# Near-token matmuls: one of 416 columns and one of 208, or three of 208 summed in the same columns

## The chip, the cores and the metric

One Trainium2 chip, all 8 cores, one program on each with its own token order and no exchange between cores. The metric is device time in microseconds of the slowest core for one execution. Cores 0 to 3 are one die, 4 to 7 the other.

## What is computed

A two-layer hybrid transformer on 16 meta tokens and 512 sequence tokens, width 1024, feed-forward width 2816, in fp32:

```python
for l in range(DEPTH):                      # 2 layers
    h = h + 0.5 * swiglu(rms_norm(h, ffn1_norm[l]), ...)
    hn = rms_norm(h, mix_norm[l])
    if l % 2 == 0:
        h = h + ab_mixer(hn, ...)           # differential + latent attention, all keys
    else:
        h = h + swa_mixer(hn, ...)          # window of 128 with sinks and meta tokens
    h = h + 0.5 * swiglu(rms_norm(h, ffn2_norm[l]), ...)
return rms_norm(h, final_norm)[:, BLOCK:]
# swiglu(x) = (silu(x @ w_gate) * (x @ w_up)) @ w_down
```

## The kernel before

**Tokens.** A core owns 64 tokens. The first feed-forward and the keys and values of the first attention need all 528 tokens ("all" stages). From the output projection of the first attention on, through the second feed-forward of layer 0 and the first of layer 1, a core needs only 208 "near" tokens: 16 meta, 128 of halo, 64 own (NEAR = 208). After the window attention only its own 64 remain. The table below gives the times of these stages.

**Three products for one.** Matmuls run on fp32r operands. To keep fp32 accuracy, each weight and each activation is split into a high and a low part: ScalarE copies a raw unit of weights (128 x 1024) into w_hi, VectorE subtracts it from the raw unit into w_lo, and activations are kept with the parts side by side as x[:, k, 0, :] and x[:, k, 1, :]. A tile of 128 output features sums w_hi·x_hi + w_hi·x_lo + w_lo·x_hi over blocks of 128 contraction rows: 8 blocks for the gate, up and output projection tiles, 11 for a tile of one half of the down projection. A unit of weights holds 8 blocks.

**The near form.** For near tokens near_tokens (L685) issues two matmuls a block. The first has w_hi as weights and both parts of x as moving data, 2 x 208 = 416 columns; high products land in columns 0 to 207 of the PSUM bank, low products in columns 208 to 415. The second has w_lo and the high part of x, 208 columns, and adds to columns 0 to 207:

```python
pe.matmul(ps[:, 0:2 * NEAR].rearrange("p (c n) -> p c n", c=2), wh, x[:, :, 0:NEAR],
          start=start, stop=False)
return pe.matmul(ps[:, 0:NEAR], wl, x[:, 0, 0:NEAR], start=False, stop=stop)
```

A finished tile is thus two halves of a bank that somebody has to add:
- Gate and up tiles: ScalarE's lo_part (L1173) copies columns 208 to 415 into gl or ul and counts part_taken; VectorE adds columns 0 to 207 to it (ga, L1551; ua, L1561). Then VectorE multiplies the gate by the norm (gn, L1554), ScalarE takes Silu (sn, L1197), VectorE multiplies by the up tile (pa, L1568), GpSimd multiplies by the norm again (pn, L2013), ScalarE and GpSimd make the high and low part of the gated feature (act_near, L1182 and L2015).
- Down and output projection tiles: VectorE makes two passes, n_sum = scale·half + h (L1590), then h = scale·other half + n_sum (L1592).
All other near tiles (queries of the first attention, keys and values of the window attention) also use near_tokens, with adds of their own.

**The order of the work** is written out by hand, one program for each engine, with semaphores between them. TensorE goes through the stages in order and, within one, through the tiles; near tiles cycle through two bank pairs of two banks each, and tile_free makes TensorE wait until VectorE has counted tile_out for the tile four (at a stage's start sometimes two) before. lo_ready counts weight units split, used counts tiles done, act_lo_ready the features ready for the down projection, xg_lo_ready the residual rows ready for the next stage. ScalarE and VectorE place the splits of later weight units between their other steps (splits.upto). The first two output projection tiles are issued in pieces between steps of the attention (first_out, L952), the other six by out_rest (L764). At the start of a stage with a norm, 14 blocks of the first two tiles are issued before the last residual row is there. SP issues all weight loads, 512 KB a unit, each when its slot has been split.

In the all stages the helper all_tokens (L675) issues six matmuls of 264 columns a block: four with w_hi, two with w_lo.

Of the kernel before, what the change touches and what calls it, by code (L numbers as in the profile page):

```python
# [21 lines left out]
ALU = mybir.AluOpType  # L22
# [3 lines left out]
P = 128  # L26
# [95 lines left out]
def plan(w):  # L122
# [4 lines left out]
    def add(kind, tiles, order=None, packed=None, **more):  # L127
        st = Stage(kind, tiles, **more)
        for t in tiles:
# [4 lines left out]
            if t.near and kind != "dn":  # L134
                at["part"] += 1
                t.part = at["part"]
# [195 lines left out]
def build(nc, x_t, w_gu, w_dn, w_ab, w_uq, w_ukv, w_abo, w_skv, w_sq, w_swo, w_gu3, w_dn3, params, row, consts,  # L332
# [12 lines left out]
    with ctx:  # L345
# [328 lines left out]
        def _(pe):  # L674
# [17 lines left out]

            def column_sums(a, rows_in, n, own_too=False):
# [37 lines left out]
            def gate_up(st):  # L731
                x = xg_near if st.near else xg
                tokens = near_tokens if st.near else all_tokens
                for n, t in enumerate(st.tiles):
# [4 lines left out]
                    for k in range(KD):  # L739
# [6 lines left out]
                        if st.near and n == 0 and k == KD - 1:  # L746
# [4 lines left out]
                            for k2 in range(KD - 1):  # L751
                                near_tokens(banks(beside), beside.units[0], k2, x[:, k2, :, :], k2 == 0, False)
# [11 lines left out]
            def out_rest(st):  # L764

                for t in st.tiles[2:]:
                    tile_free(t)
                    pe.wait_ge(lo_ready, t.units[0] + 1)
                    for k in range(KD):
                        mm = near_tokens(banks(t), t.units[0], k, o_act[:, k, :, :], k == 0, k == KD - 1)  # L770
                    mm.then_inc(used, 1)

            def down(st):
# [4 lines left out]
                for i, (d, k) in enumerate(st.order):  # L778
# [10 lines left out]
                    mm = (near_tokens if st.near else all_tokens)(  # L789
# [162 lines left out]
            def first_out(n, heads):  # L952
# [7 lines left out]
                for k in heads:  # L960

                    pe.wait_ge(*((o_lo, k + 1) if k < DH else (m_lo, k - DH + 1)))
                    mm = near_tokens(banks(t), u, k, o_act[:, k, :, :], k == 0, k == KD - 1)
# [189 lines left out]
        def _(act):  # L1153
# [24 lines left out]
            def gate_up(st):  # L1178
# [5 lines left out]
                for i in range(len(st.tiles) // 2):  # L1184
                    g, u = st.tiles[2 * i], st.tiles[2 * i + 1]
                    f = st.f0 + i
                    if st.near:
                        lo_part(g, gl)
                        if i == 0:
                            lo_part(u, ul)  # L1190
                            splits.upto(u.last_unit)
                    splits.upto(g.last_unit)
                    if st.near:
# [4 lines left out]
                        if i:  # L1198
                            lo_part(u, ul)
# [239 lines left out]
        def _(dve):  # L1439
# [96 lines left out]
            def gate_up(st):  # L1536
# [7 lines left out]
                for i in range(len(st.tiles) // 2):  # L1544
# [4 lines left out]
                    if st.near:  # L1549
                        dve.wait_ge(part_taken, g.part)  # L1550
                        dve.tensor_tensor(ga[:, :], gp[:, 0:NEAR], gl[:, :], ALU.add  # L1551
                                          ).then_inc(tile_out, 1)
                        dve.wait_ge(tile_out, g.o + 1)
                        dve.tensor_tensor(gn[:, :], ga[:, :], n_rbc[:, :], ALU.mult).then_inc(g_ready, 1)  # L1554
# [4 lines left out]
                    if st.near:  # L1559
                        dve.wait_ge(part_taken, u.part)  # L1560
                        dve.tensor_tensor(ua[:, :], up[:, 0:NEAR], ul[:, :], ALU.add  # L1561
                                          ).then_inc(tile_out, 1)
                        dve.wait_ge(tile_out, u.o + 1)
# [4 lines left out]
                        dve.tensor_tensor(pa[:, :], sn[:, :], ua[:, :], ALU.mult).then_inc(mixed, 1)  # L1568
# [14 lines left out]
            def down(st):  # L1583
                for d, t in enumerate(st.tiles):
# [3 lines left out]
                    if st.near:  # L1588
                        row_h = h[:, 0, d, 0:NEAR]
                        step(dve.scalar_tensor_tensor(out=n_sum[:, :], in0=ps[:, NEAR:2 * NEAR], scalar=st.scale,  # L1590
# [595 lines left out]
```

## Time and profile before

| | us |
|---|---|
| median of the runs | 1067.72 (1066.43 to 1069.01, 2 runs) |
| the profiled execution | 1067.36 |
| its span on the slowest core (core 5) | 1065.6 |
| all-token feed-forward | 10 to 415 |
| projections and attention | 415 to 601 |
| rest of the output projection (near) | 607 to 623 |
| four near halves, gate/up and down | 623 to 945 |
| window attention, own feed-forward | 945 to 1066 |

The stage times are starts of the first matmul of each stage on core 5, from the timeline. "PE" is TensorE's matmuls and "PEld" its weight loads; the profile lists every matmul and its load separately, with starts as recorded and ends as modelled. A matmul's listed length (0.26 us for 208 columns) is therefore not its share of the engine's time; the distance from start to start is. DVE is VectorE, ACT ScalarE, POOL GpSimd.

### The profile page before, as it was taken

The page shows a single profiled execution, that of the slowest core. Times are in us where ns is not written, and L with a number is a line of the kernel's source. Part 1 is how long each engine was busy: PE and PEld are TensorE (multiplying, and loading weights), DVE is VectorE, ACT ScalarE, POOL GpSimd, SP SyncE. Part 2 cuts the span into 40 slices and gives each one's busy share as a digit, 9 for nine tenths or more (in the row PEclk, how much of TensorE's full clock was granted, in tenths as well). Part 3 has the DMA queues.
Part 4 walks back from the last instruction along what each step waited for, and adds up shares of the span by engine and source line. Part 5 has one row for each costly group of instructions (what it writes and reads, how often), then busy time and mean ns, then how long its engine had stood idle before and what let it go on. Part 6 is the DMA issues. An engine that isn't in the chain of part 4 may idle for free.

```text
span 1065.6 us, 17886 instructions; the slowest of 8 cores (1046.6 to 1065.6 us)
## 1 busy us (share of the span) xinstructions
PE 1032.6 (97%) x7350; PEld 959.9 (90%) x7350; DVE 606.6 (57%) x914; ACT 419.6 (39%) x735; POOL 157.7 (15%) x167
## 2 busy tenths in 40 slices
PE   6999999999999999999989999999999999997998
PEld 6999999999999999999867789999999999973652
DVE  6434443234444555566665589879889879873000
ACT  5322222123232222323254466556566556643110
POOL 0002000000000123000001035314335214320000
PEclk9888888999999999999999999999999999998887
DMA  8522222323323232223300289987677768979990
GB/s 253 158 83 80 80 80 79 97 85 97 94 86 100 75 99 86 55 75 97 103 1 22 62 264 343 324 267 234 205 217 226 217 211 261 311 231 335 322 327 10
DMA packets 48321, 169.17 MB, mean 159 GB/s; under 512 B 5488, under 2 KB 7792, under 8 KB 48112
## 3 DMA queue, kind: packets, MB, share of 16 engines
q1 hardware_dynamic: 48096, 167.90, 50.9%
q8 instruction: 58, 0.95, 0.4%
q14 instruction: 23, 0.19, 0.1%
q10 hardware_dynamic: 144, 0.13, 0.0%
HBM read 167.75 MB, written 0.26 MB: 158 GB/s over the span
## 4 chain that ended last, share of the span: by engine, by line
PE 85%; issue 8%; DVE 4%; ACT 1%; DMA 1%; POOL 0%; SPq 0%; DVEq 0%; POOLq 0%; ACTq 0%
PE tile L681 44%; PE tile L689 22%; PE tile L691 10%; PE tile L971 2%; PE aux L912 1%; DVE w_lo L1457 1%; DMA x_in<-x_t 1%; PE tile L880 1%; PE aux L699 1%; PE aux L713 1%; PE aux L900 0%; DVE neg_max L1711 0%; DVE xg_near L1472 0%; PE aux L825 0%; PE aux L819 0%
## 5 line engine op out<-in xcount | busy, mean ns | idle before, releaser
L681 PE MATMUL tile<-xg,w_hi 128*128 128x264 f32 x1760 | 300.6, 295 | 10.1 <-DVE xg L1472 10.0
L681 PEld LDWEIGHTS tile<-xg,w_hi 128*128 128x128 f32 x1760 | 257.9, 202 | 10.9 <-issue 10.2
L1160 ACT ACTIVATE w_hi<-raw 128x1024 fp32r<-128x1024 f32 (+1 forms) x131 | 129.2, 987 | 315.8 <-PE tile L681 304.9
L689 PE MATMUL tile<-xg_near,w_hi 128*128 128x416 f32 x720 | 217.5, 367 | 2.0 <-DVE xg_near L1472 2.0
L691 PE MATMUL tile<-xg_near,w_lo 128*128 128x208 f32 x720 | 185.9, 258 | 0.0
L681 PE MATMUL tile<-xg,w_lo 128*128 128x264 f32 x880 | 184.8, 293 | 0.0
L1457 DVE TENSOR_TENSOR w_lo<-raw,w_hi 128x1024 fp32r<-128x1024 f32 (+1 forms) x131 | 155.2, 1185 | 28.8 <-ACT w_hi L1160 26.7
L681 PEld LDWEIGHTS tile<-xg,w_lo 128*128 128x128 f32 x880 | 144.6, 201 | 0.0
L689 PEld LDWEIGHTS tile<-xg_near,w_hi 128*128 128x128 f32 x720 | 134.9, 187 | 3.8 <-DVE xg_near L1472 3.1
L691 PEld LDWEIGHTS tile<-xg_near,w_lo 128*128 128x128 f32 x720 | 137.2, 191 | 0.0
L681 PE MATMUL tile<-act_all,w_hi 128*128 128x264 f32 x704 | 115.5, 287 | 0.0
L689 PE MATMUL tile<-act_near,w_hi 128*128 128x416 f32 x352 | 105.8, 367 | 0.0
L1457 DVE TENSOR_TENSOR w_lo<-raw_more,w_hi 128x1024 fp32r<-128x1024 f32 x72 | 97.5, 1355 | 6.9 <-ACT w_hi L1160 4.5
L681 PEld LDWEIGHTS tile<-act_all,w_hi 128*128 128x128 f32 x704 | 98.9, 193 | 0.0
L691 PE MATMUL tile<-act_near,w_lo 128*128 128x208 f32 x352 | 90.6, 257 | 0.0
L1160 ACT ACTIVATE w_hi<-raw_more 128x1024 fp32r<-128x1024 f32 x72 | 75.5, 1054 | 16.3 <-PE tile L691 16.0
L681 PE MATMUL tile<-act_all,w_lo 128*128 128x264 f32 x352 | 71.7, 286 | 0.0
L2015 POOL TENSOR_TENSOR act_near<-pn,act_near 128x208 fp32r<-128x208 f32 x44 | 60.6, 1377 | 69.5 <-ACT act_near L1182 69.5
L691 PEld LDWEIGHTS tile<-act_near,w_lo 128*128 128x128 f32 x352 | 67.1, 191 | 0.0
L689 PEld LDWEIGHTS tile<-act_near,w_hi 128*128 128x128 f32 x352 | 65.9, 187 | 0.3
L1574 DVE TENSOR_TENSOR row<-tile,rbc 128x528 f32<-128x528 f32 x21 | 14.9, 708 | 74.6 <-PE tile L681 74.6
L681 PEld LDWEIGHTS tile<-act_all,w_lo 128*128 128x128 f32 x352 | 55.3, 192 | 0.0
(288 smaller groups left out, 1208.2 us busy)
## 6 DMA issues: line engine op xcount, KB each, us to landing
raw<-w_gu SPq DMA_DIRECT2D x64, 512.0 KB, 4.2
raw_more<-w_gu SPq DMA_DIRECT2D x61, 512.0 KB, 5.7
raw_more<-w_dn SPq DMA_DIRECT2D x34, 512.0 KB, 5.1
raw<-w_dn SPq DMA_DIRECT2D x32, 512.0 KB, 4.0
raw_held<-w_gu SPq DMA_DIRECT2D x30, 512.0 KB, 7.5
raw<-w_ab SPq DMA_DIRECT2D x17, 512.0 KB, 3.8
raw_held<-w_dn SPq DMA_DIRECT2D x12, 512.0 KB, 11.7
raw<-w_abo SPq DMA_DIRECT2D x8, 512.0 KB, 3.7
```

The costliest lines, as they stand in the source:

```text
L681: mm = pe.matmul(pair[:, bank, 0:HALF_T], wt, x[:, part, bank * HALF_T:(bank + 1) * HALF_T], start=start and n == 0, stop=stop and n == 2)
L689: pe.matmul(ps[:, 0:2 * NEAR].rearrange("p (c n) -> p c n", c=2), wh, x[:, :, 0:NEAR], start=start, stop=False)
L691: return pe.matmul(ps[:, 0:NEAR], wl, x[:, 0, 0:NEAR], start=False, stop=stop)
L699: mm = pe.matmul(aux_ps[a % 2][0:width, 0, j:j + 1], r[:, t0:t0 + width], ones[:, 0:1], start=i == 0, stop=i == len(rows_in) - 1)
L713: mm = pe.matmul(aux_ps[a % 2][:, bank, col:col + width], rstd[0:width, j:j + 1].to_broadcast([width, P]), ident[0:width, 0:width], start= ...
L880: pe.matmul(cols, dq[hd][c][:, q0:q0 + nq], dk[hd][:, ks], start=True, stop=True)
L912: mm = pe.matmul(value_ps, v[0:n, j, vs], pt[hd % 2][0:n, j, :], start=j == 0, stop=j == len(KEY_TILES) - 1)
L971: mm = pe.matmul(ps[64 * half:64 * half + OWN, 0:n].rearrange("p (a b) -> p a b", a=moving.shape[1]), stationary, moving, start=start, sto ...
L1160: act.activation(hi, raw, ACT.Copy).then_inc(hi_ready, 1)
L1457: dve.tensor_tensor(lo, raw, hi, ALU.subtract).then_inc(lo_ready, 1)
L1574: dve.tensor_tensor(as_wide(u_buf), wide(up), as_wide(rbc), ALU.mult).then_inc(tile_out, 1)
L2015: pool.tensor_tensor(act_near[:, i, 1, :], pn[:, :], act_near[:, i, 0, :], ALU.subtract).then_inc(act_lo_ready, 1)
```

## The change

A new helper, near_in_place, issues three matmuls of 208 columns a block, all into columns 0 to 207: w_hi with the high part, w_hi with the low part, w_lo with the high part. It is used for the near gate, up and down tiles and for the output projection. Other near tiles keep near_tokens. With no second half of a bank, lo_part and the adds go: VectorE's product with the norm and its product with the Silu's result read the bank itself, and the residual takes one pass.

```diff
+            def near_in_place(ps, u, blk, x, start, stop):
+                wh = w_hi[u % W_SLOTS][:, blk * P:(blk + 1) * P]
+                wl = w_lo[u % W_SLOTS][:, blk * P:(blk + 1) * P]
+                for n, (wt, part) in enumerate(((wh, 0), (wh, 1), (wl, 0))):
+                    mm = pe.matmul(ps[:, 0:NEAR], wt, x[:, part, 0:NEAR], start=start and n == 0, stop=stop and n == 2)
+                return mm
...
-                tokens = near_tokens if st.near else all_tokens
+                tokens = near_in_place if st.near else all_tokens
```

ScalarE, gate and up:

```diff
-                    if st.near:
-                        lo_part(g, gl)
-                        if i == 0:
-                            lo_part(u, ul)
-                            splits.upto(u.last_unit)
+                    if st.near and i == 0:
+                        splits.upto(u.last_unit)
...
-                        if i:
-                            lo_part(u, ul)
```

VectorE, gate and up:

```diff
-                        dve.wait_ge(part_taken, g.part)
-                        dve.tensor_tensor(ga[:, :], gp[:, 0:NEAR], gl[:, :], ALU.add
-                                          ).then_inc(tile_out, 1)
+                        if i:
+                            dve.wait_ge(silu_ready, f)
+                        dve.tensor_tensor(gn[:, :], gp[:, 0:NEAR], n_rbc[:, :], ALU.mult).then_inc(tile_out, 1)
                         dve.wait_ge(tile_out, g.o + 1)
-                        dve.tensor_tensor(gn[:, :], ga[:, :], n_rbc[:, :], ALU.mult).then_inc(g_ready, 1)
+                        dve.sem_inc(g_ready, 1)
...
-                        dve.wait_ge(part_taken, u.part)
-                        dve.tensor_tensor(ua[:, :], up[:, 0:NEAR], ul[:, :], ALU.add
-                                          ).then_inc(tile_out, 1)
-                        dve.wait_ge(tile_out, u.o + 1)
                         dve.wait_ge(silu_ready, f + 1)
...
-                        dve.tensor_tensor(pa[:, :], sn[:, :], ua[:, :], ALU.mult).then_inc(mixed, 1)
+                        dve.tensor_tensor(pa[:, :], sn[:, :], up[:, 0:NEAR], ALU.mult).then_inc(tile_out, 1)
+                        dve.wait_ge(tile_out, u.o + 1)
+                        dve.sem_inc(mixed, 1)
```

VectorE, down and output projection:

```diff
-                        step(dve.scalar_tensor_tensor(out=n_sum[:, :], in0=ps[:, NEAR:2 * NEAR], scalar=st.scale,
-                                                      in1=row_h, op0=ALU.mult, op1=ALU.add))
-                        dve.scalar_tensor_tensor(out=row_h, in0=ps[:, 0:NEAR], scalar=st.scale, in1=n_sum[:, :],
+                        dve.scalar_tensor_tensor(out=row_h, in0=ps[:, 0:NEAR], scalar=st.scale, in1=row_h,
                                                  op0=ALU.mult, op1=ALU.add).then_inc(tile_out, 1)
```

The three other places that call near_tokens for these tiles (the 14 early blocks, out_rest and first_out, and down) change to near_in_place in the same way.

TensorE, three blocks of a down projection tile (tile is the bank, act_near the gated features with both parts), before:

```order
2087 L689 MATMUL tile<-act_near,w_hi_138 128x416
2088 L691 MATMUL tile<-act_near,w_lo_142 128x208
2089 L689 MATMUL tile<-act_near,w_hi_138 128x416
2090 L691 MATMUL tile<-act_near,w_lo_142 128x208
2091 L689 MATMUL tile<-act_near,w_hi_138 128x416
2092 L691 MATMUL tile<-act_near,w_lo_142 128x208
```

and the same place now:

```order
2087 L698 MATMUL tile<-act_near,w_hi_138 128x208 x2
2088 L698 MATMUL tile<-act_near,w_lo_142 128x208
2089 L698 MATMUL tile<-act_near,w_hi_138 128x208 x2
2090 L698 MATMUL tile<-act_near,w_lo_142 128x208
2091 L698 MATMUL tile<-act_near,w_hi_138 128x208 x2
2092 L698 MATMUL tile<-act_near,w_lo_142 128x208
```

The order of the blocks is the same; the matmul of 416 columns has become two of 208 with the same weights.

VectorE, one feature (a gate and an up tile) of the first near half, before (gl and ul are ScalarE's copies of the half banks, w_lo the low parts of weight units for later tiles):

```order
480 L1551 TENSOR_TENSOR ga<-tile,gl 128x208 [waits part_taken,used]
481 L1554 TENSOR_TENSOR gn<-ga,n_rbc 128x208 [waits tile_out]
482 L1457 TENSOR_TENSOR w_lo_140<-raw_held_133,w_hi_136 128x1024 [waits hi_ready]
483 L1561 TENSOR_TENSOR ua<-tile,ul 128x208 [waits part_taken,used]
484 L1568 TENSOR_TENSOR pa<-sn,ua 128x208 [waits gated,silu_ready,tile_out]
485 L1457 TENSOR_TENSOR w_lo_141<-raw_held_134,w_hi_137 128x1024 [waits hi_ready]
486 L1551 TENSOR_TENSOR ga<-tile,gl 128x208 [waits part_taken,used]
```

and now:

```order
468 L1556 TENSOR_TENSOR gn<-tile,n_rbc 128x208 [waits silu_ready,used]
469 L1460 TENSOR_TENSOR w_lo_140<-raw_held_133,w_hi_136 128x1024 [waits tile_out,hi_ready]
470 L1568 TENSOR_TENSOR pa<-sn,tile 128x208 [waits gated,silu_ready,used]
471 L1460 TENSOR_TENSOR w_lo_141<-raw_held_134,w_hi_137 128x1024 [waits tile_out,hi_ready]
472 L1556 TENSOR_TENSOR gn<-tile,n_rbc 128x208 [waits silu_ready,used]
```

The two adds are gone, the splits stand where they stood, and two steps have new waits: gn for the Silu before it, pa for the up tile itself.

VectorE, two tiles of the output projection, before (xg_near is the low part of the next stage's activations):

```order
441 L1590 SCALAR_TENSOR_TENSOR n_sum<-tile,h 128x208 [waits used]
442 L1592 SCALAR_TENSOR_TENSOR h<-tile,n_sum 128x208 [waits vec_step]
443 L1457 TENSOR_TENSOR w_lo_142<-raw_115,w_hi_138 128x1024 [waits hi_ready,tile_out]
444 L1472 SCALAR_TENSOR_TENSOR xg_near<-h,par,xg_near 128x208 [waits xg_hi_ready]
445 L1590 SCALAR_TENSOR_TENSOR n_sum<-tile,h 128x208 [waits used]
446 L1592 SCALAR_TENSOR_TENSOR h<-tile,n_sum 128x208 [waits vec_step]
447 L1457 TENSOR_TENSOR w_lo_139<-raw_112,w_hi_135 128x1024 [waits hi_ready,tile_out]
448 L1472 SCALAR_TENSOR_TENSOR xg_near<-h,par,xg_near 128x208 [waits xg_hi_ready]
```

and now:

```order
439 L1592 SCALAR_TENSOR_TENSOR h<-tile,h 128x208 [waits used]
440 L1460 TENSOR_TENSOR w_lo_142<-raw_115,w_hi_138 128x1024 [waits hi_ready,tile_out]
441 L1475 SCALAR_TENSOR_TENSOR xg_near<-h,par,xg_near 128x208 [waits xg_hi_ready]
442 L1592 SCALAR_TENSOR_TENSOR h<-tile,h 128x208 [waits used]
443 L1460 TENSOR_TENSOR w_lo_139<-raw_112,w_hi_135 128x1024 [waits hi_ready,tile_out]
444 L1475 SCALAR_TENSOR_TENSOR xg_near<-h,par,xg_near 128x208 [waits xg_hi_ready]
```

One pass a tile is gone and nothing has changed places. In all VectorE has 128 instructions fewer and ScalarE 88; the order on GpSimd and SP is the same as before.

## Rows read from the trace of the kernel before

**Rows 1.** The page, part 1: busy us, share of the span, instructions.
```profile
PE 1032.6 (97%) x7350; PEld 959.9 (90%) x7350; DVE 606.6 (57%) x914; ACT 419.6 (39%) x735; POOL 157.7 (15%) x167
```

**Rows 2.** Busy time by stretch, in a near feed-forward half.
```profile
core 5: us, PE busy (x) PEld busy (x) DVE busy (x) ACT busy (x) POOL busy (x), PEclk, DMA share, GB/s
700.00:750.00 50.00, 50.00 (x336) 49.77 (x334) 42.22 (x61) 30.39 (x57) 17.90 (x16) 1.00 0.75 232
```

**Rows 3.** Waits of TensorE's matmuls, 630 to 950 us: total, times, longest.
```profile
PE tile L689 <- DVE xg_near L1472: 0.7, 1, 0.7
```

**Rows 4.** Timeline of matmuls, near down projection: start us, us, what.
```profile
700.10 0.26 PE L691 MATMUL tile<-act_near,w_lo 128*128 128x208 f32 x1
700.20 0.37 PE L689 MATMUL tile<-act_near,w_hi 128*128 128x416 f32 x1
700.40 0.26 PE L691 MATMUL tile<-act_near,w_lo 128*128 128x208 f32 x1
...
702.21 0.26 PE L691 MATMUL tile<-act_near,w_lo 128*128 128x208 f32 x1
702.30 0.37 PE L689 MATMUL tile<-act_near,w_hi 128*128 128x416 f32 x1
```

**Rows 5.** Timeline of weight loads, the same stretch.
```profile
700.11 0.19 PEld L689 LDWEIGHTS tile<-act_near,w_hi 128*128 128x128 f32 x1
700.22 0.19 PEld L691 LDWEIGHTS tile<-act_near,w_lo 128*128 128x128 f32 x1
700.41 0.19 PEld L689 LDWEIGHTS tile<-act_near,w_hi 128*128 128x128 f32 x1
```

**Rows 6.** Busy time by stretch: the granted clock at two other places.
```profile
420.70:422.20 1.50, 1.50 (x16) 1.50 (x14) 0.00 (x0) 1.06 (x1) 0.00 (x0) 1.00 0.23 82
602.00:605.00 3.00, 3.00 (x13) 2.92 (x12) 0.00 (x0) 0.00 (x0) 0.00 (x0) 0.50 0.41 154
```

**Rows 7.** Timeline, output projection blocks at the half clock.
```profile
602.34 0.38 PE L691 MATMUL tile<-o_act,w_lo 128*128 128x208 f32 x1
602.34 0.33 PEld L689 LDWEIGHTS tile<-o_act,w_hi 128*128 128x128 f32 x1
602.51 0.59 PE L689 MATMUL tile<-o_act,w_hi 128*128 128x416 f32 x1
602.55 0.33 PEld L691 LDWEIGHTS tile<-o_act,w_lo 128*128 128x128 f32 x1
602.90 0.38 PE L691 MATMUL tile<-o_act,w_lo 128*128 128x208 f32 x1
```

**Rows 8.** Timeline of weight loads: sums of squares, matmuls of one column.
```profile
420.75 1.43 PEld L699 LDWEIGHTS aux<-con,square_sum 128*128 128x128 f32 x12
```

**Rows 9.** Timeline of weight loads, all-token stage.
```profile
250.02 0.55 PEld L681 LDWEIGHTS tile<-xg,w_hi 128*128 128x128 f32 x4
250.50 0.31 PEld L681 LDWEIGHTS tile<-xg,w_lo 128*128 128x128 f32 x2
```

**Rows 10.** Line 689 by what it reads: count, ns min/median/max, first and last start.
```profile
L689 PE MATMUL tile<-xg_near,w_hi x720: 362/367/463, 623.4 to 949.3; 128*128 128x416 f32 x180
L689 PE MATMUL tile<-act_near,w_hi x352: 362/367/371, 679.8 to 944.5; 128*128 128x416 f32 x176
L689 PE MATMUL tile<-o_act,w_hi x64: 362/367/588, 596.2 to 623.1; 128*128 128x416 f32 x64
```

**Rows 11.** Timeline, output projection and the start of the next stage; in brackets idle time.
```profile
608.30 0.46 PE L689 MATMUL tile<-o_act,w_hi 128*128 128x416 f32 x1
...
617.07 0.36 DVE L1590 SCALAR_TENSOR_TENSOR n_sum<-tile,h 128x208 f32<-128x208 f32 x1
...
617.87 1.23 DVE L1457 TENSOR_TENSOR w_lo<-raw,w_hi 128x1024 fp32r<-128x1024 f32 x1
...
619.74 0.36 DVE L1590 SCALAR_TENSOR_TENSOR n_sum<-tile,h 128x208 f32<-128x208 f32 x1
...
629.80 0.43 DVE L1472 SCALAR_TENSOR_TENSOR xg_near<-h,par,xg_near 128x208 fp32r<-128x208 f32 x1 [0.62 <-ACT xg_near L1167]
...
630.29 0.46 PE L689 MATMUL tile<-xg_near,w_hi 128*128 128x416 f32 x1 [0.67 <-DVE xg_near L1472]
```

More of the change, by code:

```diff
@@ L133, in add @@
             t.units = []
-            if t.near and kind != "dn":
+            if t.near and kind not in ("dn", "gu"):
                 at["part"] += 1
@@ L751, in gate_up @@
                             for k2 in range(KD - 1):
-                                near_tokens(banks(beside), beside.units[0], k2, x[:, k2, :, :], k2 == 0, False)
+                                near_in_place(banks(beside), beside.units[0], k2, x[:, k2, :, :], k2 == 0, False)
                             pe.wait_ge(xg_lo_ready, KD * (st.norm + 1))
@@ L769, in out_rest @@
                     for k in range(KD):
-                        mm = near_tokens(banks(t), t.units[0], k, o_act[:, k, :, :], k == 0, k == KD - 1)
+                        mm = near_in_place(banks(t), t.units[0], k, o_act[:, k, :, :], k == 0, k == KD - 1)
                     mm.then_inc(used, 1)
@@ L788, in down @@
                     x = act_near if st.near else act_all
-                    mm = (near_tokens if st.near else all_tokens)(
+                    mm = (near_in_place if st.near else all_tokens)(
                         banks(t), u, i % BLOCKS, x[:, k, :, :], k == 0, k == FH - 1)
@@ L962, in first_out @@
                     pe.wait_ge(*((o_lo, k + 1) if k < DH else (m_lo, k - DH + 1)))
-                    mm = near_tokens(banks(t), u, k, o_act[:, k, :, :], k == 0, k == KD - 1)
+                    mm = near_in_place(banks(t), u, k, o_act[:, k, :, :], k == 0, k == KD - 1)
                 if heads[-1] == KD - 1:
```

## Prediction

> **What bounds the kernel now.** I read the page's busy shares first: TensorE is busy for 97% of the span [rows 1]. Then the busy time by stretch: in a near feed-forward stretch TensorE is busy without a gap at full granted clock, while VectorE (42 of 50 us) and ScalarE (30) have room [rows 2]. The list of waits over 630 to 950 us, where the four near feed-forward halves lie, has one entry on TensorE's matmuls, 0.7 us in all [rows 3]. So the change acts on the time through the pace of TensorE's own stream; what it saves on VectorE and ScalarE is worth nothing, save where those two hold TensorE up, at the end of the output projection.
>
> "Busy" says nothing about pace, because weight loads and matmuls overlap, so the timeline comes next. One block (128 contraction rows of one tile) is today a matmul of 416 columns and one of 208. A 208 starts at 700.10, the 416 behind it at 700.20, the next 208 at 700.40; from 700.20 to 702.30 seven blocks pass, 0.300 us each [rows 4]. Every matmul has a weight load of its own [rows 5].
>
> **The price of a block.** The change sends the same 624 columns in three matmuls of 208, with three weight loads in place of two. By columns alone nothing changes; the question is whether a load still hides under 208 columns.
>
> The load that starts with the 208 at 700.11 is followed by one at 700.22, and that by one at 700.41: 0.11 and 0.19 in turn [rows 5]. Under the long matmul a load has time to spare. Under the short one the next load cannot start for 0.11, although the 416 is listed as starting after 0.09 to 0.10 [rows 4]. The load behind the 416 begins 0.02 after the 416's listed start, the one behind the 208 0.01 after: the 416 was still waiting for its own weights. So already now the short matmul occupies 0.11 and the long one 0.19.
>
> Three other stretches bear this out. At a granted clock of 0.50 [rows 6] a block takes 0.56, from 602.34 to 602.90; the loads are 0.21 apart under the short matmul, which itself gives way after 0.17, and the load behind the 416 starts 0.04 late [rows 7]. The load slows with the clock and is still the longer. In the sums of squares a matmul has one moving column, so that only the load sets the pace: twelve loads take 1.43 us, and less the last one's 0.19 (the length of one, [rows 5]) that is 1.24 over 11, 0.113 each, at full clock [rows 6, 8]. And in the all-token stage four matmuls with the same weights have four loads: the next two come 0.48 later, 0.120 a matmul of 264 columns [rows 9]. Repeated weights are loaded again, so the second matmul with the high part pays for its load too.
>
> The Trainium skill (TensorE: Matmul & The Clock Gate, section LDWEIGHTS (loading the stationary operand)) puts a load at its columns over 1.2 GHz, 107 ns for 128. The 0.11 of the load rows agrees. With that figure as the pace a block would take 0.320, and the sum below would come to an estimated 1088 us.
>
> So a matmul of 208 columns between others of 208 lasts as long as a load. Bounds from rows: 0.105 at the least (what still prints as 0.11), and 0.120 at the most, the pace of the 264-column chain, in case that is the load's pace and not the columns'. I take 0.109: the load spacing in this very stream is the nearest row, and the one-column chain's 0.113 says to stay in its upper half and not at 0.105. A block is then 3 x 0.109 = 0.327 in place of 0.300: +0.027, with ends at +0.015 and +0.060.
>
> **How many blocks.** Matmuls of 416 columns: 720 read the near tokens' activations, 352 the gated features, 64 the attention output [rows 10]. Sixteen of the 720 belong to keys and values of the window attention (two tiles of eight blocks), which keep the old form. That leaves 704 + 352 = 1056 feed-forward blocks and 64 of the output projection. Fourteen of the feed-forward blocks are issued before 630.29, while the projection's end is awaited, and are counted with it.
>
> - 1042 feed-forward blocks at +0.027: **+28.1 us** (ends +15.6 and +62.5). Nothing hides this: TensorE has no idle time there.
> - Output projection. VectorE takes 2.67 us a tile there (617.07 to 619.74), TensorE 8 x 0.300 = 2.40, so VectorE falls behind, and TensorE waits for it until 630.29 [rows 11]. The removed pass over the bank's second half is 0.36 of the 2.67; VectorE then needs 2.31 and TensorE 2.62. From 608.30 TensorE has 50 projection blocks and the 14 others: 64 x 0.327 = 20.9, and 0.1 for the first load, so it reaches 629.3. VectorE is done by then: last tile complete at 608.4 + 50 x 0.327 = 624.8, a weight split of 1.23 in front, then 0.36 for the remaining pass, taken as long as the removed one, 0.62 of waiting for ScalarE and 0.43 [rows 11], 627.4. **-1.0 us**; should VectorE still hold TensorE, 0.
> - The 14 projection blocks ahead of 608, in gaps of the attention's end: seven fall into the half-clock stretch, where a block would go from 0.56 to 3 x 0.21 = 0.63, together 0.5, and seven cost 0.2. Part hides in waits for attention outputs: **+0.4 us** (0 to 0.7).
>
> **What I cost at nothing.** Removed on ScalarE: 88 copies of a half bank. On VectorE: 88 adds and 40 passes, at 0.36 each (the pass in [rows 11]) 46 us of an engine for which TensorE does not wait here. The gate's product with the norm now waits for the Silu before it, since both use one buffer; behind it on VectorE stand two weight splits, but that Silu belongs to the feature before, two tiles or 5 us back. The up tile stays in its bank until VectorE has multiplied it by the Silu's result; TensorE wants the bank four tiles later, 9.6 us. Were that cover gone, each feature could cost TensorE about one pass, 0.4 us, 17 in all; I see nothing that would use up 9.6. GpSimd and the DMA queue keep their order, and a slower TensorE asks for weights less often.
>
> Sum: 28.1 - 1.0 + 0.4 = +27.5 us. The profiled execution took 1067.36 us (its span of 1065.6 and 1.8 around it), so 1094.9. The median of the runs shown is 1067.72, 0.36 above the profiled one: **1095 us**, 2.6% slower. A measurement of this kernel can tell about 2% (21 us) from no change.
>
> **Rivals.**
> 1. *A load costs 0.120 with its hand-over.* By the 0.17 of 208 columns at half clock, 264 columns would need 0.108 at full clock, and that chain runs at 0.120. If the load makes the difference, a block takes 0.360: +62.5 - 0.6, so 1130. Against it: loads 0.11 apart [rows 5]. Paces between 0.112 and this give 1104 to 1130.
> 2. *Columns alone decide: not slower.* If a second load can run ahead while the first waits to be used, the pace is that of the short matmul's listed starts, 0.095, a block 0.285: -15.6 - 1.0, so 1051. It decides as soon as the pace of loads falls under 0.095. With the half of 0.17, 0.085, a block is 0.255 and the time 1020. For it: the listed starts [rows 4]. Against it: the one-column chain, where nothing but loads could have run ahead, and did not [rows 8]. The Trainium skill states such a rule (same page, section Back-to-back issue gap): an isolated matmul takes its columns over 2.4 GHz plus 2.5 ns, 89 ns here; an estimated block of 0.268 and 1033 us. The 0.11 between loads speaks against it too.
> 3. *The second load of the same weights is skipped: no change.* A block then has two loads, 0.095 + 0.095 + 0.11 = 0.300, and the time is 1067. Against it: four loads for four matmuls [rows 9].
>
> **How the numbers follow.** Load-bound at 0.105 to 0.112, 1082 to 1104 us: 0.76, of which 0.06 below 1089, the 2% bound. Load-bound and dearer, up to 1130: 0.10. Columns alone: 0.08, of which 0.03 below 1046. No second load: 0.05. Dearer still by some unforeseen wait: 0.01. Slower by over 2%: 0.70 + 0.10 = 0.80. Faster by over 2%: 0.03. Between: 0.17. The range runs from 1084, just inside the first case, to 1114, into the second.
>
> **What would show it.** In the changed profile: loads 0.107 to 0.113 apart throughout a near stretch, three to a block; a block of 0.32 to 0.335; TensorE's waits from the first near tile on still within a microsecond or so; the sums of squares behind the output projection about a microsecond earlier against 608.30. Wrong would be: load spacing below 0.10, fewer loads than matmuls, or a near stretch in which TensorE waits for VectorE.

## Result and profile after

The changed kernel takes 1103.69 us (median of 11 runs); the kernel before took 1067.8 (10 runs) in the same comparison. The ratio of the comparison is 1.0354, 95% interval 1.0315 to 1.0394 (the two medians alone give 1.034): slower by 3.5%, where 2.6% was forecast. The profiled execution took 1101.45 us, its span 1099.6 on core 5. The ratios here and below leave out executions in which one die ran longer at a lower granted clock; in one set of experiments cores 4 to 7 did so with every kernel, the one before included, and only cores 0 to 3 are read there.

The page, part 1, and the busy time in the stretch of [rows 2], of the changed kernel:

```profile
PE 1067.9 (97%) x8470; PEld 997.5 (91%) x8470; DVE 549.5 (50%) x786; ACT 400.0 (36%) x647; POOL 150.6 (14%) x167
```
```profile
700.00:750.00 50.00, 50.00 (x450) 50.00 (x449) 30.51 (x37) 22.92 (x32) 11.54 (x12) 1.00 0.67 200
```

TensorE issues 1120 matmuls more, one for each block, and as many loads. VectorE falls from 42 to 31 busy us of 50 and ScalarE from 30 to 23 [rows 2], and none of it shortens anything there: TensorE was and is busy throughout, and in 50 us it now does 150 blocks in place of 168.

The timeline of weight loads in the changed kernel, at the place of [rows 5] (a row of x2 holds two loads):

```profile
700.02 0.30 PEld L698 LDWEIGHTS tile<-act_near,w_hi 128*128 128x128 f32 x2
700.24 0.19 PEld L698 LDWEIGHTS tile<-act_near,w_lo 128*128 128x128 f32 x1
700.36 0.30 PEld L698 LDWEIGHTS tile<-act_near,w_hi 128*128 128x128 f32 x2
700.58 0.19 PEld L698 LDWEIGHTS tile<-act_near,w_lo 128*128 128x128 f32 x1
...
701.36 0.19 PEld L698 LDWEIGHTS tile<-act_near,w_hi 128*128 128x128 f32 x1
```

Four blocks pass from 700.02 to 701.36, twelve loads: 1.34 / 12 = 0.112 a load, 0.335 a block. The 0.11 and 0.19 in turn of [rows 5] have become 0.11 throughout. The matmuls of the same stretch start at the same pace, 0.11 after one another:

```profile
700.12 0.38 PE L698 MATMUL tile<-act_near,w_hi 128*128 128x208 f32 x2
700.34 0.27 PE L698 MATMUL tile<-act_near,w_lo 128*128 128x208 f32 x1
700.45 0.39 PE L698 MATMUL tile<-act_near,w_hi 128*128 128x208 f32 x2
```

The count and the first and last start of the down projections' matmuls, of the changed kernel, beside the same view in [rows 10]:

```profile
L698 PE MATMUL tile<-act_near,w_hi x704: 272/274/280, 682.4 to 977.8; 128*128 128x208 f32 x176
```

From the first down block to the last are 880 blocks (352 of the down projections, 3 x 176 of the gate and up tiles between). They took 944.5 - 679.8 = 264.7 us, 0.301 each, and take 977.8 - 682.4 = 295.4, 0.336 each. At +0.0349 the 1042 blocks of the prediction's main term are 36.3 us.

The end of the output projection, which answers to [rows 11]: TensorE's timeline of the changed kernel, from the last 50 projection blocks (the second piece of the projection, below) to the sums of squares of the next stage, and the row of the kernel before at which its sums began.

```profile
605.75 0.48 PE L698 MATMUL tile<-o_act,w_hi 128*128 128x208 f32 x2
...
627.62 0.39 PE L698 MATMUL tile<-xg_near,w_hi 128*128 128x208 f32 x2
627.84 0.27 PE L698 MATMUL tile<-xg_near,w_lo 128*128 128x208 f32 x1
627.95 0.43 PE L707 MATMUL aux<-con,n_square_sum 128*128 128x1 f32 x4
```
```profile
630.99 0.18 PE L699 MATMUL aux<-con,n_square_sum 128*128 128x1 f32 x1
```

This took 630.99 - 608.30 = 22.7 us before and takes 627.95 - 605.75 = 22.2, and all eight cores of either profile agree within 0.02. TensorE no longer idles at the first tiles of the stage; the idle times in brackets of [rows 11] are gone, although its 64 blocks there are dearer.

### The profile page after: what moved, and what is told of

Its sections match the earlier page's. It is cut to its first block, busy times and chain, and to the rows that moved or that the text cites. A ratio compares the mean times of both kernels' runs of the same rounds, so it can differ in the third digit from the quotient of the medians.

```text
span 1099.6 us, 19952 instructions; the slowest of 8 cores (1081.2 to 1099.6 us)
## 1 busy us (share of the span) xinstructions
PE 1067.9 (97%) x8470; PEld 997.5 (91%) x8470; DVE 549.5 (50%) x786; ACT 400.0 (36%) x647; POOL 150.6 (14%) x167
## 4 chain that ended last, share of the span: by engine, by line
PE 88%; issue 7%; DVE 2%; ACT 1%; DMA 1%; POOL 0%; SPq 0%; DVEq 0%; POOLq 0%; ACTq 0%
PE tile L681 44%; PE tile L698 34%; PE tile L979 2%; PE tile L689 1%; PE aux L920 1%; PE tile L888 1%; PE tile L691 1%; DMA x_in<-x_t 1%; PE aux L707 1%; PE aux L721 1%; PE aux L908 0%; DVE neg_max L1711 0%; PE aux L833 0%; PE aux L827 0%; PE tile L890 0%
## 5 line engine op out<-in xcount | busy, mean ns | idle before, releaser
L681 PEld LDWEIGHTS tile<-xg,w_hi 128*128 128x128 f32 x1760 | 257.1, 201 | 10.9 <-issue 10.5
L698 PE MATMUL tile<-xg_near,w_hi 128*128 128x208 f32 x1408 | 236.5, 274 | 0.0
L698 PEld LDWEIGHTS tile<-xg_near,w_hi 128*128 128x128 f32 x1408 | 214.0, 192 | 0.0
L698 PE MATMUL tile<-xg_near,w_lo 128*128 128x208 f32 x704 | 193.0, 274 | 0.0
L1460 DVE TENSOR_TENSOR w_lo<-raw,w_hi 128x1024 fp32r<-128x1024 f32 (+1 forms) x131 | 151.4, 1156 | 41.1 <-ACT w_hi L1168 39.9
L698 PE MATMUL tile<-act_near,w_hi 128*128 128x208 f32 x704 | 118.1, 274 | 0.0
L1460 DVE TENSOR_TENSOR w_lo<-raw_more,w_hi 128x1024 fp32r<-128x1024 f32 x72 | 89.9, 1249 | 41.8 <-ACT w_hi L1168 40.9
L698 PEld LDWEIGHTS tile<-act_near,w_hi 128*128 128x128 f32 x704 | 107.0, 192 | 0.0
L698 PE MATMUL tile<-act_near,w_lo 128*128 128x208 f32 x352 | 96.6, 274 | 0.0
L1168 ACT ACTIVATE w_hi<-raw_held 128x1024 fp32r<-128x1024 f32 x36 | 37.9, 1057 | 43.0 <-PE tile L698 43.0
```

The costliest lines, as they stand in the source:

```text
L681: mm = pe.matmul(pair[:, bank, 0:HALF_T], wt, x[:, part, bank * HALF_T:(bank + 1) * HALF_T], start=start and n == 0, stop=stop and n == 2)
L698: mm = pe.matmul(ps[:, 0:NEAR], wt, x[:, part, 0:NEAR], start=start and n == 0, stop=stop and n == 2)
L1168: act.activation(hi, raw, ACT.Copy).then_inc(hi_ready, 1)
L1460: dve.tensor_tensor(lo, raw, hi, ALU.subtract).then_inc(lo_ready, 1)
```

## Experiments

The experiments ran on other chips than the comparison above. On two of them the kernel before took 1037 to 1038 us, so each kernel is compared with it on its own chip, and a time that was expected for the first chip is read as a difference. Where cores 0 to 3 alone are given, on a third chip, the kernel before had spans of 1031 to 1038 us on them. Load theory, in the expectations, is the mechanism of the prediction: a matmul occupies TensorE for its own columns or for the next weight load, whichever is longer. Blocks are measured from load to load. Beside the times two lengths are read from the timelines: the projection, from its second piece to the sums of squares, and the feed-forward, from there to the sums of squares of the window attention. The feed-forward holds the 1042 blocks; it took 318.7 us on every core of the kernel before and takes 354.8 on every core of the changed one.

### Summed in the same columns, or apart

The changed stream has two new features, a third load and three matmuls running that add into the same columns. This kernel has the first without the second; it is the kernel before with

```diff
-                pe.matmul(ps[:, 0:2 * NEAR].rearrange("p (c n) -> p c n", c=2), wh, x[:, :, 0:NEAR],
-                          start=start, stop=False)
+                pe.matmul(ps[:, 0:NEAR], wh, x[:, 0, 0:NEAR], start=start, stop=False)
+                pe.matmul(ps[:, NEAR:2 * NEAR], wh, x[:, 1, 0:NEAR], start=False, stop=stop, skip_group_check=True)
                 return pe.matmul(ps[:, 0:NEAR], wl, x[:, 0, 0:NEAR], start=False, stop=stop)
```

> The kernel before with its matmul of 416 columns cut into two of 208 that write the two halves of the bank as before; the copies of the half bank and the adds stay. Load theory: three loads of 128 columns a block, so 0.335 us a block as in the changed kernel, although no columns are summed in place; about 1105 us, with the saved VectorE and ScalarE work not there. Rival (adding twice running into the same columns is what costs): the hi-lo product now goes elsewhere, so a block falls back towards 0.300 and the time to about 1070.

It ran twice. In the profiled execution of the first run cores 0 to 3 had spans of 1070.7 to 1072.2 us against the 1031 to 1038 of the kernel before, on average 37 more, as expected (1105 against 1068). The second run was for the time:

> The kernel before with its matmul of 416 columns cut into two of 208 that write the two halves of the bank as before, once more, for a time: load theory 0.335 us a block and a ratio of 1.034 to 1.039 to the kernel before, a little more than the changed kernel's, which saves VectorE's second pass at the output projection. Rival (summing in the same columns costs): a ratio near 1.00.

1074.22 us, ratio 1.0349 (1.0332 to 1.0367). Weight loads in its timeline:

```profile
700.05 0.19 PEld L697 LDWEIGHTS tile<-xg_near,w_hi 128*128 128x128 f32 x1
700.16 0.19 PEld L698 LDWEIGHTS tile<-xg_near,w_hi 128*128 128x128 f32 x1
700.27 0.19 PEld L699 LDWEIGHTS tile<-xg_near,w_lo 128*128 128x128 f32 x1
...
701.05 0.19 PEld L697 LDWEIGHTS tile<-xg_near,w_hi 128*128 128x128 f32 x1
```

Nine loads in 1.00, 0.111 each, and the feed-forward takes 354.8 us, as in the changed kernel. The bank has its two halves again and the adds are back, and the loss is there in full: the third matmul with its load is the cause, not the columns it adds into.

### The saved work by itself

The changed kernel with the old two matmuls. Nothing adds the second half of the bank, so the product of high weights and low activations is missing from the near sums.

```diff
-                for n, (wt, part) in enumerate(((wh, 0), (wh, 1), (wl, 0))):
-                    mm = pe.matmul(ps[:, 0:NEAR], wt, x[:, part, 0:NEAR], start=start and n == 0, stop=stop and n == 2)
-                return mm
+                pe.matmul(ps[:, 0:2 * NEAR].rearrange("p (c n) -> p c n", c=2), wh, x[:, :, 0:NEAR],
+                          start=start, stop=False)
+                return pe.matmul(ps[:, 0:NEAR], wl, x[:, 0, 0:NEAR], start=False, stop=stop)
```

> The changed kernel with the old two matmuls a block (416 and 208 columns); nothing adds the second half of the bank, so the product of the high weights and the low activations is left out of the near sums. It has the change's shorter work on VectorE and ScalarE and the old TensorE stream. Load theory: 0.300 us a block, and the saved work alone is worth 1 to 3 us, at the output projection: 1064 to 1067 us. Rival (the new waits in the feed-forward cost, or the saved work is worth much more than that): over 1070, or under 1058.

> The changed kernel with the old two matmuls a block, the half bank of the high weights and low activations left out of the sums, once more, for a time: load theory 0.300 us a block, 19.9 us from the second piece of the projection to the sums of squares, and 2 to 3 us less than the kernel before, all of it there. Rival (the saved work in the feed-forward also pays): over 4 us less.

In the first run cores 0 to 3 had spans of 1028 to 1034 us against 1031 to 1038, on average 2.7 less. In the second, two runs took 1033.75 and 1034.57 against a median of 1038.07, 3.5 to 4.3 less; two runs give no interval. In the profile of the second the projection's second piece starts at 592.45 and the sums of squares at 612.34:

```profile
592.45 0.45 PE L697 MATMUL tile<-o_act,w_hi 128*128 128x416 f32 x1
...
612.34 0.44 PE L707 MATMUL aux<-con,n_square_sum 128*128 128x1 f32 x4
```

That is 19.9 us in place of 22.7, so 2.8 us stand at the output projection, on every core of the profile. The feed-forward takes 318.4 us (318.7 on two cores) against 318.7: the new waits there cost nothing, and the saved work there is worth 0.3 at most. What the two times show beyond these 3 us is not seen in the stages; single runs of the kernel before lie between 1036.1 and 1039.2. The changed kernel's 22.2 is then 19.9 and 64 x 0.035 = 2.2 for the dearer blocks.

### Fewer columns

Only 104 columns in the third matmul; the product of the low weights is left out for the other 104 tokens.

```diff
-                for n, (wt, part) in enumerate(((wh, 0), (wh, 1), (wl, 0))):
-                    mm = pe.matmul(ps[:, 0:NEAR], wt, x[:, part, 0:NEAR], start=start and n == 0, stop=stop and n == 2)
+                for n, (wt, part, cols) in enumerate(((wh, 0, NEAR), (wh, 1, NEAR), (wl, 0, NEAR // 2))):
+                    mm = pe.matmul(ps[:, 0:cols], wt, x[:, part, 0:cols], start=start and n == 0, stop=stop and n == 2)
```

> The changed kernel with only 104 columns in the third matmul of a block; the product of the low weights with the other 104 near tokens is left out. Load theory: the pace is the load's, a block stays at 0.335 us and the time at 1102 to 1105. Rival (columns set the pace): 104 fewer of 624 columns, 0.046 to 0.056 a block less, 0.28 to 0.29, and about 1045 to 1055 us.

On cores 0 to 3 the spans are 1070.9 to 1073.2 us in the profiled execution, as with 208 columns summed apart (1070.7 to 1072.2 above), and the feed-forward takes 354.9 us. The matmuls on core 0:

```profile
700.16 0.43 PE L698 MATMUL tile<-xg_near,w_hi 128*128 128x208 f32 x2
700.43 0.23 PE L698 MATMUL tile<-xg_near,w_lo 128*128 128x104 f32 x1
700.50 0.44 PE L698 MATMUL tile<-xg_near,w_hi 128*128 128x208 f32 x2
...
701.16 0.44 PE L698 MATMUL tile<-xg_near,w_hi 128*128 128x208 f32 x2
```

Three blocks in 1.00, 0.333, with a sixth of the columns gone. Half a matmul taken away returns nothing, as the load theory says. The row of the 104-column matmul starts 0.07 ahead of the next, but the time reappears in the two before it (0.27 for two), while the loads of this stretch stay 0.11 apart: a listed start does not tell when the matmul before it made way, so the pace is read from the loads.

### More columns

240 columns, and in another kernel 320, in the first and third matmul. The added ones are read from the same buffer into bank columns that nobody uses.

```diff
-                for n, (wt, part) in enumerate(((wh, 0), (wh, 1), (wl, 0))):
-                    mm = pe.matmul(ps[:, 0:NEAR], wt, x[:, part, 0:NEAR], start=start and n == 0, stop=stop and n == 2)
+                both = x.rearrange("p c n -> p (c n)")
+                for n, (wt, c0, cols) in enumerate(((wh, 0, 240), (wh, NEAR, NEAR), (wl, 0, 240))):
+                    mm = pe.matmul(ps[:, 0:cols], wt, both[:, c0:c0 + cols], start=start and n == 0,
+                                   stop=stop and n == 2)
```

> The changed kernel with 240 columns in the first and third matmul of a block, the 32 more running on into the next columns of the same buffer and into bank columns that nothing reads. Load theory: a matmul of 240 columns needs 0.110 at the pace of the 264-column chain, still no more than a load, so a block stays at 0.335 to 0.337 us and the time within 3 us of the changed kernel. Rival (columns set the pace): 64 more of 624 columns, 0.03 a block, about 1135 to 1140 us.

> The changed kernel with 320 columns in the first and third matmul of a block, the added columns read from the same buffer and not used. Load theory: these two now outlast a load, at the pace of the 264-column chain 0.145 each, and only the 208 between them waits for one: 0.145 + 0.145 + 0.112 = 0.402 us a block, about +70 us on the changed kernel. Rival (columns and loads add up): 0.335 + 224 x 0.00046 = 0.437 us a block, about +107 us.

With 240 columns cores 0 to 3 take 1070.1 to 1073.6 us in the profiled execution, and the feed-forward 356.5 against 354.8: 64 columns more a block for 1.7 us, where columns as the pace would have cost some 30 (0.03 a block). With 320 the time is 1149.79 (one run), 112 us over the kernel before on its chip (1037.49), so 77, where about 70 was expected, over the changed stream as timed there in the next experiment (1073.23); (0.403 - 0.335) x 1120 blocks make 76. The loads of both kernels, 240 on core 0 first:

```profile
700.14 0.30 PEld L699 LDWEIGHTS tile<-xg_near,w_hi 128*128 128x128 f32 x2
700.37 0.19 PEld L699 LDWEIGHTS tile<-xg_near,w_lo 128*128 128x128 f32 x1
...
701.15 0.30 PEld L699 LDWEIGHTS tile<-xg_near,w_hi 128*128 128x128 f32 x2
```
```profile
699.83 0.34 PEld L699 LDWEIGHTS tile<-act_near,w_hi 128*128 128x128 f32 x2
700.12 0.19 PEld L699 LDWEIGHTS tile<-act_near,w_lo 128*128 128x128 f32 x1
...
701.04 0.34 PEld L699 LDWEIGHTS tile<-act_near,w_hi 128*128 128x128 f32 x2
```

Three blocks of 240 in 1.01, 0.337 a block; three of 320 in 1.21, 0.403, where 0.402 was expected of the load theory and 0.437 of columns and loads added up. Each step takes the longer of its columns and the next load, and at 240 columns the two are about equal.

### The order of the three, and a smaller load

First the order: high-high, low-high, high-low, so that no two matmuls within a block have the same weights in succession (the last of one block and the first of the next have different ones anyway).

```diff
-                for n, (wt, part) in enumerate(((wh, 0), (wh, 1), (wl, 0))):
+                for n, (wt, part) in enumerate(((wh, 0), (wl, 0), (wh, 1))):
```

> The changed kernel with the order high-high, low-high, high-low in a block, so that no two matmuls running have the same weights. Load theory: a repeated load costs what a new one does, so nothing changes: 0.335 us a block and the changed kernel's time. Rival (a load of the weights already there is cheaper, or partly skipped): a block gets dearer than 0.335.

1073.23 us, ratio 1.0342 (1.0326 to 1.0359). The loads:

```profile
700.15 0.19 PEld L698 LDWEIGHTS tile<-xg_near,w_lo 128*128 128x128 f32 x1
700.26 0.30 PEld L698 LDWEIGHTS tile<-xg_near,w_hi 128*128 128x128 f32 x2
...
701.49 0.19 PEld L698 LDWEIGHTS tile<-xg_near,w_lo 128*128 128x128 f32 x1
```

Four blocks in 1.34, 0.335 each, and a feed-forward of 354.8 us: no change against the two kernels that keep the weights twice running. A load of weights that are already in place costs what any other does.

Then, in this order, 64 of the 128 weight columns in the middle matmul; the product of the low weights is left out for half the features.

```diff
-                for n, (wt, part) in enumerate(((wh, 0), (wl, 0), (wh, 1))):
-                    mm = pe.matmul(ps[:, 0:NEAR], wt, x[:, part, 0:NEAR], start=start and n == 0, stop=stop and n == 2)
+                for n, (wt, part, rows) in enumerate(((wh, 0, P), (wl, 0, 64), (wh, 1, P))):
+                    mm = pe.matmul(ps[0:rows, 0:NEAR], wt[:, 0:rows], x[:, part, 0:NEAR], start=start and n == 0,
+                                   stop=stop and n == 2)
```

> The same order, high-high, low-high, high-low, with only 64 of the 128 weight columns in the low-high matmul; the product of the low weights is left out for the other 64 features of each tile. Load theory: that load takes 0.058 and hides under the matmul ahead of it, which falls back to its own 0.0955; the other two stay at 0.112: 0.319 us a block, about 1085 to 1088. Rival (a fixed price for each matmul or load instruction): 0.335 and about 1103.

1055.75 us (one run) against the 1073.23 of the full load. The expected time was written for the chip of the first comparison, where the changed kernel takes 1103; the difference, 15 to 18 us, is what to compare, and it is 17.5. The feed-forward falls from 354.8 to 339.0 us. The loads:

```profile
700.09 0.30 PEld L698 LDWEIGHTS tile<-xg_near,w_hi 128*128 128x128 f32 x2
700.31 0.14 PEld L698 LDWEIGHTS tile<-xg_near,w_lo 128*64 128x64 f32 x1
700.41 0.30 PEld L698 LDWEIGHTS tile<-xg_near,w_hi 128*128 128x128 f32 x2
...
701.05 0.30 PEld L698 LDWEIGHTS tile<-xg_near,w_hi 128*128 128x128 f32 x2
```

Three blocks in 0.96, 0.320 each, with as many matmuls, loads and moving columns as before. One load is smaller, and its matmul writes 64 features in place of 128; that a smaller matmul by itself returns nothing, the kernel with 104 columns has shown. A price fixed for each instruction would have left 0.335.

### The output projection alone

The kernel before with near_in_place in first_out and out_rest only, and one residual pass in that stage:

```diff
-                        mm = near_tokens(banks(t), t.units[0], k, o_act[:, k, :, :], k == 0, k == KD - 1)
+                        mm = near_in_place(banks(t), t.units[0], k, o_act[:, k, :, :], k == 0, k == KD - 1)
...
+                        own = st.act is None
+                        if not own:
-                        step(dve.scalar_tensor_tensor(out=n_sum[:, :], in0=ps[:, NEAR:2 * NEAR], scalar=st.scale,
+                            step(dve.scalar_tensor_tensor(out=n_sum[:, :], in0=ps[:, NEAR:2 * NEAR], scalar=st.scale,
...
```

> The kernel before with the new form in the output projection alone (its 64 blocks and its residual passes); the feed-forward keeps the old two matmuls and the adds. Load theory: 64 blocks dearer by 0.035 are 2.2 us, against some 2.7 us that TensorE no longer waits for VectorE at the next stage's start: from the second piece of the projection to the sums of squares 22.2 us in place of 22.7, and the time as before, within 1 us either way. Rival (the shorter residual pass is worth more, or the dearer blocks are not hidden): a change of more than 2 us.

1037.01 us, ratio 0.9995 (0.9985 to 1.0004): no change. In the profile the second piece starts at 593.45 and the sums at 615.09, 21.6 us (so on all eight cores) where 22.2 was expected:

```profile
593.45 0.48 PE L698 MATMUL tile<-o_act,w_hi 128*128 128x208 f32 x2
...
615.09 0.44 PE L707 MATMUL aux<-con,n_square_sum 128*128 128x1 f32 x4
```

The expectation counted 64 dearer blocks; the 14 of the next stage keep the old form here, so 50 are: 19.9 + 50 x 0.035 = 21.65.

### The relief without the loads

What the change buys is the wait at the output projection. This kernel takes the first residual pass off VectorE there and leaves TensorE's stream as it was: ScalarE copies the half bank, GpSimd adds it to the residual, VectorE makes one pass. In the code, act is ScalarE, pool GpSimd and dve VectorE; GpSimd's add stands between its sums of squares.

```diff
+                    if st.act is None:
+                        act.wait_ge(used, t.done_at)
+                        if d >= 2:
+                            act.wait_ge(out_added, d - 1)
+                        act.activation((gl, ul)[d % 2][:, :], banks(t)[:, NEAR:2 * NEAR], ACT.Copy).then_inc(out_part, 1)
...
+                    pool.wait_ge(out_part, d + 1)
+                    pool.tensor_tensor((ga, ua)[d % 2][:, :], (gl, ul)[d % 2][:, :], h[:, 0, d, 0:NEAR], ALU.add
+                                       ).then_inc(out_added, 1)
...
+                        added = (ga, ua)[d % 2] if st.act is None else n_sum
-                        dve.scalar_tensor_tensor(out=row_h, in0=ps[:, 0:NEAR], scalar=st.scale, in1=n_sum[:, :],
+                        dve.scalar_tensor_tensor(out=row_h, in0=ps[:, 0:NEAR], scalar=st.scale, in1=added[:, :],
```

> The kernel before with TensorE's stream as it was, and only the first residual pass of the output projection taken off VectorE: ScalarE copies the half bank and GpSimd adds it to the residual, VectorE makes one pass. Load theory: no load is added, and TensorE no longer waits for VectorE at the next stage's start: from the second piece of the projection to the sums of squares about 20 us in place of 22.7, and 2 to 3 us (0.2 to 0.3%) less in all than before. Rival (the longer chain through three engines at the last tiles takes the gain back): 22 us or more there, and no change or slower.

1035.82 us against 1038.07, ratio 0.9979 (0.9969 to 0.9989): 0.2% less than the kernel before. The timeline on its slowest core, TensorE and one of GpSimd's adds (L1981), idle time in brackets:

```profile
590.02 0.45 PE L690 MATMUL tile<-o_act,w_hi 128*128 128x416 f32 x1
...
607.41 0.46 PE L690 MATMUL tile<-xg_near,w_hi 128*128 128x416 f32 x1 [0.34 <-DVE xg_near L1478]
607.45 1.54 POOL L1981 TENSOR_TENSOR ua<-ul,h 128x208 f32<-128x208 f32 x1 [0.92 <-POOL n_square_sum L1999]
...
610.57 0.46 PE L690 MATMUL tile<-xg_near,w_hi 128*128 128x416 f32 x1 [0.51 <-DVE xg_near L1478]
...
611.26 0.44 PE L700 MATMUL aux<-con,n_square_sum 128*128 128x1 f32 x4
```

21.2 us in place of 22.7, not the 20 expected, and so on all eight cores. Two waits remain, 0.34 and 0.51. The chain of work that ended in the second goes back through VectorE, ScalarE and VectorE again to GpSimd's add for the last tile, which is listed with 1.54 us where the seven adds before it have 0.63 to 0.68. About half of the 2.8 is had. The feed-forward lasts 318.7 us as before. So the expectation missed on the stage. It held for the time, 2.25 us less, but of these the stages show 1.45; where the other 0.8 come from is not shown.

### The two stages in every kernel

| kernel | a block | projection | feed-forward |
|---|---|---|---|
| before | 0.300 | 22.7 | 318.7 |
| changed | 0.335 | 22.2 | 354.8 |
| summed apart | 0.335 | 22.8 | 354.8 |
| the saved work by itself | 0.300 | 19.9 | 318.4 (two cores 318.7) |
| 104 columns in the third matmul | 0.335 | 22.2 | 354.9 |
| 240 columns in two matmuls | 0.337 | 22.3 | 356.5 |
| 320 columns in two matmuls | 0.403 | 26.7 | 426.0 |
| another order | 0.335 | 22.2 | 354.8 |
| another order, one load of 64 columns | 0.320 | 21.2 | 339.0 |
| new form in the projection alone | 0.300 | 21.6 | 318.7 |
| the relief | 0.300 | 21.2 | 318.7 |

All in us, "a block" in the feed-forward. Within a profile the cores that are read agree to 0.04 us, save the two that are named.

## Why the prediction was right, and where a size was off

- **What bounds the kernel: right.** TensorE's own pace decided; 57 us of VectorE's and 20 us of ScalarE's busy time went (606.6 to 549.5, 419.6 to 400.0) and bought 2.8 us at the one place named, and 0.3 at most elsewhere.
- **A load hides no longer under 208 columns: right,** and shown from three sides: fewer columns give nothing back, 240 columns cost next to nothing (0.337 a block against 0.335), and a load of half the size gives back 0.015 a block.
- **The size of the load: 0.109 was taken, 0.1117 came.** The main term was +28.1 and measured +36.2 (the feed-forward, 354.83 against 318.65). This is the step that was mis-sized. The choice fell on the spacing in the stream itself [rows 5], which printed as 0.11, over the 0.113 of the one-column chain [rows 8]. But the spacing in [rows 5] is between a load under a short matmul and one under a long one, and the one-column chain is load upon load, which is what the changed stream has. 3 x 0.113 = 0.339 would have given +40.6, half as far off on the other side; and the chain's own steps are 0.1115 in the trace, behind a first one of 0.118 that the 0.113 takes in. A load made under a matmul of 208 columns for a longer one behind it is followed after 0.108, in the kernel before and again in the one with 320 columns. Why this is less than the 0.112 of a chain was not tried.
- **The output projection: -1.0 predicted, -0.5 measured** (22.2 against 22.7), the same error: 64 blocks at 0.335 and not 0.327 are 0.5. With the relief of 2.8 and 64 x 0.035 = 2.2 it closes.
- **The projection blocks within the attention: +0.4 predicted, +0.3 measured.** The half-clock stretch of [rows 6] lies on core 5 alone in the profile of before, and on core 2 alone in that of the changed kernel. From the first projection block to the second piece these two took 12.09 and 12.41 us; the other cores took 10.5 before and 10.8 now. At half clock a block went from 0.56 to 0.64, where 0.63 was forecast.
- **The sum.** The three terms as measured make 36.2 - 0.5 + 0.3 = 36.0, where 27.5 was forecast; the medians differ by 35.9. The spans of core 5 in the two profiles differ by 34.0: +36.2 in the feed-forward, -0.5 at the projection, and -1.7 for all the rest, of which -1.6 is the half-clock stretch that this core had before and does not have now.
- **The chances.** They have a slip of 0.01: the unforeseen wait belongs with "slower by over 2%", which is then 0.81, with 0.16 between.
- **Rivals.** The load at 0.120 with its hand-over: no, 0.112. Columns alone: no, by the kernel with 104 columns less. Skipped second load: no, by the change of order. The Trainium skill's figure (TensorE: Matmul & The Clock Gate, section LDWEIGHTS (loading the stationary operand)), 107 ns for a load of 128 columns, is 0.005 short of the measured 0.112; over three loads and 1042 blocks that is some 15 us too little, and the measurement decides. The 89 ns for 208 columns of its section Back-to-back issue gap are meant there for an isolated matmul; for a stream of loads and matmuls the same section of the Trainium skill lets both set the spacing. The stream here agrees, with 0.112 a step: the rival had carried the isolated figure over to a stream.
- **Nothing late in the feed-forward: right.** TensorE's waits in the changed kernel from 600 to 985 us (total, times, longest) are one row, which stands at 600 us, ahead of the projection's second piece; there is none after it:

```profile
PE tile L698 <- DVE o_act L1752: 1.0, 1, 1.0
```

## What to carry to other kernels

Price a matmul at the longer of its columns and the next weight load, and look for the crossing: here a load of 128 columns lasted 0.112 us at full clock, as long as some 240 columns. Cutting a wide matmul in two, or moving an addition into PSUM by a matmul of its own, adds loads that a busy share does not show; count loads, not columns, wherever the pieces are narrower than that. For a price that the stream does not show yet, take the row whose neighbours are like the new ones (load upon load), not the row that is nearest in place.

## What the runs showed that was not expected

A matmul of 264 columns takes 0.120 at full clock [rows 9], more than its load, 0.112, and more than 264 columns at twice the half-clock pace of [rows 7], 0.108. The 320 columns went at 0.145 to 0.146 ((0.403 - 0.112) / 2), against 0.131 by that pace. So at full clock columns ran at about 0.455 ns each and not at 0.41. The cause was not looked into; it is why the crossing lies at 240 columns and not at 270.
